# Order of split-precision products, shape of the value projection, and two smaller moves in a two-layer hybrid encoder

### Which function is being tuned?

```python
def swiglu(x, w_gate, w_up, w_down):          # w_gate, w_up: 1024 x 2816
    return (silu(x @ w_gate) * (x @ w_up)) @ w_down

for l in range(2):
    x = layer_norm(ALPHA * x + 0.5 * swiglu(x, *ffn1[l]))
    z = x @ w_in[l]      # 384 a_x, 384 a_gate, 384 q, 384 k, 384 v, 6 forget logits, 256 c_u
    mix = concat(rms(rg_lru part), rms(attention, 6 heads of 64), rms(s5 part)) @ w_out[l]
    x = layer_norm(ALPHA * x + mix)
    x = layer_norm(ALPHA * x + 0.5 * swiglu(x, *ffn2[l]))
```

### What was edited?

In `features` the eight 512-column matmuls of an output tile run first and its eight 256-column ones behind them. The value projection's two pieces are now the two halves of the depth (4 tiles each) by all 390 columns, accumulated in one bank for each token half; each is split as 1560 columns. The scaling of the probabilities of heads 0 and 1 moves from GpSimd to VectorE. At an FFN's entry the second token half of the up product goes to bank 6 in place of 5, and the waits on banks are placed accordingly; the wait for the parameters' bank moves to the second tile of the third gate product.

```diff
-ZPIECES = [4 * DA, 4 * DA + PC, NIN - DC, 0, PC, None, None, None, 2 * PC]
+VCOL, VW = 4 * DA, DB + HEADS
+ZPIECES = [None, None, NIN - DC, 0, PC, None, None, None, 2 * PC]
...
+        def body(t, n):
+            width = 4 * VW if n % LAYER_N in (MIX_BASE, MIX_BASE + 1) else 8 * PC
+            return t[:, slot(n), 0:width]
...
-        TOK_BANKS = ((6, 7), (4, 5))
+        TOK_BANKS = ((6, 7), (4, 6))
         def z_bank(e):
-            return (0, 2, 1, 3)[e] if e < 4 else 5 if e < 6 else e % 2
+            return e % 2 if e < 4 else 5 if e < 6 else e % 2
...
+                    if m < 2:
+                        load(mix + m, win[L, :, 4 * m:4 * m + 4, VCOL:VCOL + VW], 4, VW)
...
# GpSimd
-                attn_scale(0)
-                attn_scale(1)
# ScalarE: split_hi over body(n), the last one of an FFN no longer cut to 134 columns
                 def values_out(t):
-                    z_wait(t)
-                    A.activation(vv[:, t, 0:PC], bank[2 * t][:, 0:PC], ACT.Copy).then_inc(ly.z_evac, 1)
                     z_wait(2 + t)
-                    A.activation(flog[:, t, :], bank[2 * t + 1][:, DB - PC:VT_W], ACT.Copy).then_inc(f_evac, 1)
-                    A.activation(vv[:, t, PC:], bank[2 * t + 1][:, 0:DB - PC], ACT.Copy).then_inc(ly.z_evac, 1)
+                    A.activation(flog[:, t, :], bank[z_bank(t)][:, DB:VW], ACT.Copy).then_inc(ly.z_evac, 1)
+                    A.activation(vv[:, t, :], bank[z_bank(t)][:, 0:DB], ACT.Copy).then_inc(ly.z_evac, 1)
# VectorE
                     if n == 0:
-                        split_lo(base + FFN_N + 1, slice(0, VT_W))
+                        split_lo(base + FFN_N + 1)
...
+                def attn_scale(h):
+                    vec.wait_ge(ly.rrec_done, h + 1)
+                    V.tensor_scalar(prob[h % 2][:, 0:P], prob[h % 2][:, 0:P], rrec[:, h, 0:1], None, ALU.mult)\
+                        .then_inc(ly.pn_done, 1)
+                    V.tensor_scalar(prob[h % 2][:, P:], prob[h % 2][:, P:], rrec[:, h, 1:2], None, ALU.mult)\
+                        .then_inc(ly.pn_done, 1)
...
                 attn_recip(0)
+                attn_scale(0)
                 attn_recip(1)
+                attn_scale(1)
# TensorE, features
+                        c = slice(ft * P, (ft + 1) * P)
                         for k in range(KD):
-                            c = slice(ft * P, (ft + 1) * P)
                             T.matmul(bank[bnk + ft][:, :], hi[:, k, c], xT[:, k, :, :].rearrange("p a n -> p (a n)"),
                                      start=k == 0, stop=False)
+                        for k in range(KD):
                             ins = T.matmul(bank[bnk + ft][:, 0:SEQ], lo[:, k, c], xT_hi[:, k, :], start=False,
                                            stop=k == KD - 1)
# TensorE, an FFN's entry
+                    pe.wait_ge(ly.silu_done, f * (PAIRS + 1) + 1)
                     rows(u, 1, TOK_BANKS[1][1]).then_inc(pieces_used, 1)
...
-                        features(base + gate_pos(f, q), 4, (ly.hid_done, silu_count(f, 0)))
+                        features(base + gate_pos(f, q), 4)
                     else:
                         pe.wait_ge(parts_added, gate_sums_done(L, f, q - 1))
-                        features(base + gate_pos(f, q), 4)
+                        features(base + gate_pos(f, q), 4, (par_ready, L + 1) if f == 0 and q == 2 else None)
...
-                    if f == 0:
-                        pe.wait_ge(par_ready, L + 1)
# TensorE, the value projection
+                    if e in V_EVENTS:
+                        hi, lo = piece(whi, n0, 4, VW), piece(wlo, n0, 4, VW)
+                        k0 = 4 * (e // 2)
+                        for k in part:
+                            ins = mm3(bank[z_bank(e)][:, 0:VW], xT_hi[:, k0 + k, c], xT_lo[:, k0 + k, c], hi[:, k, :],
+                                      lo[:, k, :], k0 + k == 0, k0 + k == KD - 1)
...
-                z_event(0)
-                z_event(2, range(0, 3))
+                z_event(0, range(4))
+                z_event(2, range(0, 2))
                 turn_rows(ly, 0, 1, 0)
-                z_event(2, range(3, 5))
+                z_event(2, range(2, 3))
                 turn_rows(ly, 0, 1, 1)
-                z_event(2, range(5, KD))
+                z_event(2, range(3, 4))
                 pe.wait_ge(ly.xT_lo_done, 4)
-                z_event(1)
-                z_event(3)
+                z_event(1, range(4))
+                z_event(3, range(4))
```

More of the change, by code:

```diff
@@ L80 @@
 QCOL = 2 * DA
-ZPIECES = [4 * DA, 4 * DA + PC, NIN - DC, 0, PC, None, None, None, 2 * PC]
+VCOL, VW = 4 * DA, DB + HEADS
+ZPIECES = [None, None, NIN - DC, 0, PC, None, None, None, 2 * PC]
 WOUT_ROWS = [3 * PC, 0, PC, 2 * PC]
-VT_W = DB - PC + HEADS
 ROW = {}
@@ L296, in trunk @@
         q_ones = sem("q_ones")
-        f_evac = sem("f_evac")
         oc_done = sem("oc_done")
@@ L451, in _ @@
                 for m, col in enumerate(ZPIECES):
-                    if col is None:
+                    if m < 2:
+                        load(mix + m, win[L, :, 4 * m:4 * m + 4, VCOL:VCOL + VW], 4, VW)
+                    elif col is None:
                         qk = win[L, :, :, QCOL + (m - QK_PIECE) * P:]
@@ L673, in _, with split_hi @@
             A = nc.scalar
-            def split_hi(n, cols=slice(None)):
+            def split_hi(n):
                 act.wait_ge(raw_loaded[slot(n)], loaded(n))
-                A.activation(piece(whi, n, 8, PC)[:, :, cols], piece(raw, n, 8, PC)[:, :, cols], ACT.Copy).then_inc(hi_done, 1)
+                A.activation(body(whi, n), body(raw, n), ACT.Copy).then_inc(hi_done, 1)
             act.wait_ge(const_pool, 11)
@@ L790, in ffn @@
                     ahead(base + FFN_BASE[f] + FFN_N)
-                    if f == 0:
-                        split_hi(base + FFN_N + 1, slice(0, VT_W))
-                    else:
-                        ahead(base + LAYER_N + 1)
+                    ahead(base + FFN_BASE[f] + FFN_N + 1)
                 def outputs_in():
@@ L1073, in _, with split_lo @@
                             ALU.subtract).then_inc(lo_done, 1)
-            def split_lo(n, cols=slice(None)):
+            def split_lo(n):
                 vec.wait_ge(hi_done, n + 1)
-                V.tensor_tensor(piece(wlo, n, 8, PC)[:, :, cols], piece(raw, n, 8, PC)[:, :, cols],
-                                piece(whi, n, 8, PC)[:, :, cols].bitcast(F32), ALU.subtract).then_inc(lo_done, 1)
+                V.tensor_tensor(body(wlo, n), body(raw, n), body(whi, n).bitcast(F32), ALU.subtract).then_inc(lo_done, 1)
             for L in range(DEPTH):
@@ L1492, in forget @@
                 def forget():
-                    vec.wait_ge(f_evac, 2 * L + 2)
+                    vec.wait_ge(ly.z_evac, 3)
                     fstep(V.tensor_tensor(fx[:, 0], flog[:, :, :],
@@ L1846, in z_free @@
                     if e >= 6:
-                        pe.wait_ge(ly.z_evac, {6: 1, 7: 2}.get(e, e - 3))
+                        pe.wait_ge(ly.z_evac, {6: 2, 7: 4}.get(e, e - 3))
                 def z_event(e, part=range(KD)):
@@ L1853, in z_event @@
                     z_free(e)
+                    c = slice(h * P, (h + 1) * P)
+                    if e in V_EVENTS:
[4 more added lines that the diff above has]
+                                      lo[:, k, :], k0 + k == 0, k0 + k == KD - 1)
+                        if part[-1] == 3:
+                            ins.then_inc(ly.z_half if h == 0 else pieces_used, 1)
+                        return
                     hi, lo = piece(whi, n0, 8, PC), piece(wlo, n0, 8, PC)
-                    c = slice(h * P, (h + 1) * P)
                     for k in part:
[L1857 to L1863, removed]
+                        ins = mm3(bank[z_bank(e)][:, z_cols(e)], hi[:, k, c], lo[:, k, c], xT_hi[:, k, :],
+                                  xT_lo[:, k, :], k == 0, k == KD - 1)
                     if part[-1] == KD - 1:
```

### Where does the old version spend its time?

How to read it: one execution, slowest core, us unless ns; L and a number is a source line. 1 busy time by engine, 2 the same in 40 slices (tenths; PEclk the granted TensorE clock), 3 DMA queues, 4 the chain that set the end, 5 groups by cost and what they waited for, 6 DMA issues and landing times.

```text
span 1004.7 us, 14018 instructions
## 1 busy us (share of the span) xinstructions
PE 978.8 (97%) x5702; PEld 852.9 (85%) x5702; DVE 669.4 (67%) x800; ACT 528.5 (53%) x652; POOL 256.2 (26%) x378
## 2 busy tenths in 40 slices
PE   7999999999899999999999999999998999999997
PEld 6788888899888888888888888888998888888885
DVE  4686755777788756565777775567596886565556
ACT  4554545638882544445546444554688545454551
POOL 3029993010541000000020599900014310000000
PEclk9999999999999999999999999999999999999999
DMA  9755554474135755556495565545732375656551
GB/s 270 262 188 190 187 185 154 145 210 141 71 126 174 221 193 182 195 179 198 134 272 201 178 190 188 170 166 157 201 106 84 126 252 171 206 173 204 171 165 42
DMA packets 142191, 176.47 MB, mean 176 GB/s; under 512 B 11216, under 2 KB 126512, under 8 KB 142128
## 3 DMA queue, kind: packets, MB, share of 16 engines
q1 hardware_dynamic: 140400, 169.30, 53.3%
q0 software_dynamic: 1728, 6.29, 1.9%
HBM read 174.51 MB, written 1.05 MB: 175 GB/s over the span
## 4 chain that ended last, share of the span: by engine, by line
PE 80%; DVE 11%; ACT 2%; SPq 2%; POOL 2%; issue 2%; DMA 1%; DVEq 0%; POOLq 0%
PE bank L1641 29%; PE bank L1643 15%; PE bank L1612 11%; PE bank L1614 10%; PE bank L1613 10%; DVE wlo L1077 2%; SPq L419 2%; PE bank L1617 2%; DMA raw<-in_ffn_w_up 1%; POOL lngb L635 1%; DVE xtok L1297 1%; ACT u L879 1%; DVE xn L1325 1%; DVE xn L1331 1%; DVE xa L1407 1%
## 5 line engine op out<-in xcount | busy, mean ns | idle before, releaser
L1641 PE MATMUL bank<-xT,whi 128*128 128x512 f32 x1280 | 454.3, 399 | 2.4 <-DVE act_lo L1123 1.4
L1077 DVE TENSOR_TENSOR wlo<-raw,whi 128x2048 fp32r<-128x2048 f32 (+1 forms) x157 | 364.4, 2328 | 118.8 <-ACT whi L678 117.9
L1643 PE MATMUL bank<-xT,wlo 128*128 128x256 f32 x1280 | 359.4, 281 | 0.0
L678 ACT ACTIVATE whi<-raw 128x2048 fp32r<-128x2048 f32 (+1 forms) x157 | 297.1, 1897 | 16.5 <-DMA raw<-in_ffn_w_up 6.9
L1641 PEld LDWEIGHTS bank<-xT,whi 128*128 128x128 f32 x1280 | 240.5, 188 | 62.6 <-DVE act_lo L1123 1.7
L1643 PEld LDWEIGHTS bank<-xT,wlo 128*128 128x128 f32 x1280 | 241.8, 189 | 1.2
L1612 PE MATMUL bank<-whi,act_hi 128*128 128x512 f32 x376 | 149.2, 397 | 0.0
L1614 PE MATMUL bank<-whi,act_lo 128*128 128x512 f32 x376 | 147.0, 391 | 0.0
L1613 PE MATMUL bank<-wlo,act_hi 128*128 128x512 f32 x376 | 146.6, 390 | 0.0
L726 ACT ACTIVATE gs<-bank 128x512 f32<-128x512 f32 x40 | 23.9, 598 | 170.9 <-PE bank L1643 170.8
L1117 DVE TENSOR_TENSOR gs<-bank,gs 128x512 f32<-128x512 f32 x40 | 27.6, 691 | 106.4 <-ACT gs L726 106.2
(11 more groups left out here) (315 smaller groups left out, 1259.5 us busy)
## 6 DMA issues: line engine op xcount, KB each, us to landing
raw<-in_ffn_w_up SPq DMA_DIRECT2D x44, 1024.0 KB, 5.4
raw<-in_ffn_w_down SPq DMA_DIRECT2D x44, 1024.0 KB, 5.0
raw<-in_ffn_w_gate SPq DMA_DIRECT2D x43, 1024.0 KB, 5.3
raw<-in_w_in SPq DMA_DIRECT2D x12, 1024.0 KB, 5.3
raw<-in_w_out SPq DMA_DIRECT2D x8, 1024.0 KB, 5.1
raw<-in_w_in SPq DMA_DIRECT2D x12, 512.0 KB, 5.1
lngb<-in_ln_g POOLq DMA_DIRECT2D x6, 512.0 KB, 4.0
lngb<-in_ln_b POOLq DMA_DIRECT2D x6, 512.0 KB, 5.0
```

The costliest lines, as they stand in the source:

```text
L678: A.activation(piece(whi, n, 8, PC)[:, :, cols], piece(raw, n, 8, PC)[:, :, cols], ACT.Copy).then_inc(hi_done, 1)
L1077: V.tensor_tensor(piece(wlo, n, 8, PC)[:, :, cols], piece(raw, n, 8, PC)[:, :, cols], piece(whi, n, 8, PC)[:, :, cols].bitcast(F32), ALU.s ...
L1641: T.matmul(bank[bnk + ft][:, :], hi[:, k, c], xT[:, k, :, :].rearrange("p a n -> p (a n)"), start=k == 0, stop=False)
L1643: ins = T.matmul(bank[bnk + ft][:, 0:SEQ], lo[:, k, c], xT_hi[:, k, :], start=False, stop=k == KD - 1)
```

### How fast was the old version?

| what | before |
|---|---|
| median of three runs | 1007.64 us (1007.53 to 1009.22) |
| profiled execution | 1006.47 us, span 1004.7 us, mean granted clock 0.997 |
| TensorE busy | 978.8 us, 97% |
| VectorE busy | 669.4 us, 67% |
| ScalarE busy | 528.5 us, 53% |
| GpSimd busy | 256.2 us, 26% |
| gate and up products, 512 columns (L1641) | 1280 matmuls, mean 399 ns, 2.4 us idle ahead of them |
| gate and up products, 256 columns (L1643) | 1280 matmuls, mean 281 ns |
| down products, 512 columns (L1612, L1613, L1614) | 376 each, mean 397, 390, 391 ns |
| VectorE's split of a piece (L1077), 2048 columns mostly | 157, mean 2328 ns |

### What happened to the run time?

Change in run time: -1.7%.

The changed kernel takes 990.18 us (median of four runs, 989.84 to 990.42) against 1007.62 us before; the ratio is 0.9825 with a 95% interval of 0.9801 to 0.9849. That is 17.4 us off, where 7.5 were forecast and the range ended at 996.

The account below looks back on a forecast made before the run. The prediction took TensorE to bound the kernel, busy for 978.8 of 1004.7 us. Its terms, 5.5 + 2.6 + 0.6 - 1.2 = 7.5 us off, gave 1000.1 us, 8 times in 10 within 996 to 1005.5.

Parts of the forecast that it names:

- What bounds the kernel: Whole kernel: TensorE bounds it, busy 978.8 of 1004.7 us with small named waits, so how fast matmuls follow one another counts.
- The order of the products: FFN gate and up products: sorting 512- and 256-column matmuls instead of alternating saves 7.4 us, counted as 5.5 us.
- The value projection: Value projection in each layer: 48 matmuls of 390 columns save 2.6 us, half likely lost; 2.6 us in all.
- An FFN's entry: Start of each FFN: changed banks can give back some of the wide products' 2.4 us wait, perhaps 0.6 us.
- VectorE's added work: Layer norm and attention: VectorE splits 1560 columns instead of 1072 and scales two heads, 1.2 us lost.
- The way to the other side: FFN and mixers: 256-column runs expose weight loads, order gives nothing, VectorE's work adds over 2 us a layer; 1010 us; slower 0.05.

### Why was the prediction wrong?

I forecast 7.5 us off and 1000.1 us; the kernel took 990.18 us, 17.4 us less than before. By the traces the four FFNs gave 6.8 us, where the forecast's parts for them came to 6.1, and the two mixers 9.9 us, where 2.6 us less some of VectorE's 1.2 had been expected. The mixers are what was missed.

**What bounds the kernel.** I said that TensorE bounds it and that its named waits are small. The first part held: busy time stayed at 97 to 98%. The second is the step that failed. The largest single entry among TensorE's waits, 5.8 us in two waits, was on GpSimd's scaling of the attention probabilities of head 0, which is just what the change moves to VectorE. I counted that move only as added work on VectorE, and so as a cost.

**The main cause of the measured outcome** is that this wait went. In the kernel before, GpSimd's scaling of 128 x 256 values started 0.25 us after two of VectorE's splits of a weight piece, each a subtraction of two operands in SBUF, and ended 0.27 us after them: it took 4.62 us where it takes 0.48 us otherwise. TensorE waited 2.88 us for it in each of the two layers, and in one of them its granted clock then stood at 0.50 for some 3 us, which cost 1.7 us more. With the scaling alone moved to VectorE the kernel took 999.46 us against 1007.2, 7.7 us less. With the scaling left on GpSimd and VectorE made to start its splits only behind it, it took 999.43 us: it was not GpSimd's speed, but what ran beside it. The Trainium skill states the rule in "SBUF — State Buffer", section "Who interferes with whom": a VectorE instruction with two SBUF inputs contends with a GpSimd instruction that reads SBUF. By the same section they contend for an exclusive lock on a shared pair of ports, and the order of issue decides which of them is blocked. The traces agree as far as GpSimd goes, with 4.62 us for 0.48 us behind the splits and 0.47 us for the same instruction when, with the value projection alone changed, it started 0.24 us ahead of them; that VectorE then waits its turn is not shown.

**The order of the products** was forecast to give 5.5 us, from 0.227 us for a 512-column and 0.120 us for a 256-column matmul in runs of their own against 0.3536 us for an alternating pair. In the trace sorted runs of eight pairs take 2.79 us instead of 2.83, 6.4 us in all, and with the order alone changed the kernel took 1001.96 us, 5.2 us less. The step held. That 5.2 lies so near 5.5 is in part luck: I took the number down for slower down products, and what lowered it was the first FFN, which took 0.5 us longer behind a wait of 2.38 us and a clock of 0.50.

**The value projection** was forecast at 2.6 us: the short matmuls cost nearly as much as the long ones, fewer and wider ones save 2.6 us a layer, and the half ahead of the second tokens' xT is lost in the wait for it. The trace shows 0.178 us for 390 columns, 1.24 us gained in each second half, and the wait for xT up from 0.46 to 0.88 us. The step held. With this part alone the kernel gained 5.6 us, but some 2.7 us of that came from the GpSimd wait, which in one layer fell on another instruction. The 134-column matmuls, each with a weight load of its own, followed one another at 110 ns. The Trainium skill says in "TensorE: Matmul & The Clock Gate", section "LDWEIGHTS (loading the stationary operand)", that a load takes its columns over 1.2 in ns, an estimated 107 ns for 128. The spacing here comes near that, while the record of one such load lasts 192 ns; that the loads set the pace was not shown by a run.

**An FFN's entry** was put at 0.6 us. In the trace the waits of the wide products fell from 2.4 to 0.2 us, more than the size I gave; with the order alone they stayed at 2.4 us, now in one wait. How much of the time this part gave was not measured by itself.

**VectorE's added work** was put at 1.2 us lost. The longer split in the layer norm adds waits of 0.3 us ahead of the second tokens' transposes, but the start of the second token half did not move against the stage; and VectorE, made idle for 1.44 us ahead of its splits, cost nothing. In the whole change the first mixer gained 0.3 us less than the scaling alone and a second half give together (5.6 for 4.7 and 1.2), with a new wait of 0.3 us of TensorE on ScalarE behind the scaling; the second mixer lost nothing. The size was too large, but by no more than 1.2 us, little beside the 7.7 us that I had not counted.

**The way to the other side** that I named, a run of 256-column matmuls that exposes weight loads, did not come: eight of them take 0.95 us, 0.119 us each.

### What carries over to other kernels?

Before costing a move between engines, look up the moved instruction among the waits of the bounding engine, by its line and not by its tile's name, and compare its longest run with its usual one: 4.62 us against 0.48 us tells of something beside it, not of the work. A short GpSimd instruction on the path to TensorE should not start next to long VectorE instructions with two SBUF inputs; a wait that puts it ahead of them was worth as much here as moving it. When one engine alternates two lengths of matmul, time both in runs of their own before deciding on the order.

### What did the runs show that I had not expected?

- GpSimd did not get in between two splits that stood back to back on VectorE: it was held for both, 4.62 us beside 4.60 us.
- Which of four scalings is held turns on some tenths of a microsecond: a start 0.24 us ahead of the splits freed the first head in one layer of one run, and a change elsewhere in the kernel (the value projection) moved it.
- What decides whether the clock falls behind a wait stays open. The same 2.88 us wait was followed by a granted clock of 0.50 in the first layer and by 1.00 in the second, in the kernel before; with the value projection alone changed, the slow stretch stood behind the second layer's wait.
- The kernel before varied more than the others, and with its clock: its seven runs took from 1005.8 us at a mean granted clock of 0.998 to 1010.87 us at 0.992. With the scaling moved or waited for, eight runs took 998.91 to 1000.0 us at 0.997 to 0.999.
